# A fixed order for the opening loads of a projection, attention and gating kernel, with another order of its weight blocks

**Profiler page.** The page is one execution under the profiler, slowest core; times in us unless marked ns, Lnnn a source line. Parts: engine busy times, 40 slices in busy tenths (PEclk is TensorE's granted clock), DMA queues, the critical chain, the costliest instruction groups (busy, mean ns, idle before and its releaser), DMA issues.

```text
span 514.9 us, 10005 instructions; the slowest of 8 cores (509.0 to 514.9 us)
## 1 busy us (share of the span) xinstructions
PE 486.0 (94%) x3361; PEld 242.7 (47%) x3417; DVE 316.5 (61%) x468; ACT 326.3 (63%) x555; POOL 173.3 (34%) x221
## 2 busy tenths in 40 slices
PE   4789998899999999999999999999999999999994
PEld 1657553344554445444454445444454445444441
DVE  0757874573486457562694637763586547856776
ACT  1444346785769576867668665866569665737843
POOL 0320231471325212560226410372115833344114
PEclk8789999799999999999999999999999999999998
DMA  7999699039313921476224830557024421130125
GB/s 200 323 329 332 191 198 299 32 32 250 129 44 121 215 108 48 145 151 155 83 91 157 201 127 1 204 108 262 1 83 158 89 83 63 50 135 2 43 82 205
DMA packets 44115, 71.16 MB, mean 138 GB/s; under 512 B 27552, under 2 KB 27680, under 8 KB 44064
## 3 DMA queue, kind: packets, MB, share of 16 engines
q1 hardware_dynamic: 42768, 68.37, 44.0%
q0 software_dynamic: 1152, 2.10, 2.8%
q10 hardware_dynamic: 144, 0.05, 0.1%
HBM read 49.53 MB, written 16.78 MB: 129 GB/s over the span
## 4 chain that ended last, share of the span: by engine, by line
PE 88%; ACT 3%; issue 3%; DMA 2%; DVE 2%; POOL 0%; DVEq 0%; SPq 0%; POOLq 0%; ACTq 0%
PE pp L580 43%; PE pp L849 20%; PE pp L653 8%; PE pp L788 3%; PE pp L622 3%; DMA xa<-x 2%; PE pp L740 2%; PE pp L783 2%; PE pp L564 2%; PE pp L637 1%; PE pp L698 1%; PE pp L745 1%; PE pp L547 1%; PE pp L923 1%; ACT PT L751 1%
## 5 line engine op out<-in xcount | busy, mean ns | idle before, releaser
L580 PE MATMUL pp<-xT,w_fm 128*128 128x512 bf16 x1025 | 234.2, 381 | 3.3 <-issue 1.1
L580 PEld LDWEIGHTS pp<-xT,w_fm 128*128 128x128 bf16 x1056 | 102.2, 98 | 124.7 <-issue 4.9
L849 PE MATMUL pp<-w_out_bf,mixT 128*128 128x512 bf16 x490 | 116.7, 384 | 2.5 <-issue 1.8
L841 POOL TENSOR_TENSOR xe<-xe,bout_sb 128x1024 f32<-128x1024 f32 x28 | 66.7, 2384 | 90.1 <-DVE mixT L709 24.9
L849 PEld LDWEIGHTS pp<-w_out_bf,mixT 128*128 128x128 bf16 x512 | 48.7, 99 | 58.9 <-issue 4.1
L853 DVE TENSOR_TENSOR xe<-pp,xe 128x512 f32<-128x512 f32 x56 | 38.4, 687 | 36.0 <-PE pp L849 34.0
L751 ACT ACTIVATE PT<-pp 128x1536 bf16<-128x1536 f32 x32 | 46.3, 1446 | 18.7 <-PE pp L745 18.6
L653 PE MATMUL pp<-w_vs,xT 128*128 128x512 bf16 x222 | 51.5, 379 | 0.1
L864 DVE SCALAR_TENSOR_TENSOR xe<-xe,st_fr,gf_sb 128x1024 f32<-128x1024 f32 x28 | 36.5, 1303 | 13.0 <-POOL st_fr L862 11.3
L858 ACT ACTIVATE junk<-xe 128x1024 bf16<-128x1024 f32 x28 | 29.7, 1060 | 21.9 <-DVE xe L853 21.0
L808 ACT ACTIVATE LR<-pp,esink 128x128 f32<-128x128 f32 x128 | 36.4, 374 | 10.5 <-PE pp L788 10.5
(11 more groups left out here) (90 smaller groups left out, 572.5 us busy)
## 6 DMA issues: line engine op xcount, KB each, us to landing
xa<-x SPq DMA_DIRECT2D x32, 512.0 KB, 7.0
xe<-x SPq DMA_DIRECT2D x28, 512.0 KB, 3.6
out<-xe SPq DMA_DIRECT2D x28, 512.0 KB, 2.8
xe<-w_in SPq DMA_DIRECT2D x12, 512.0 KB, 12.1
mixT<-w_in SPq DMA_DIRECT2D x10, 512.0 KB, 13.7
w_out_bf<-w_out POOLq DMA_DIRECT2D x8, 256.0 KB, 10.8
out<-xa SPq DMA_DIRECT2D x3, 512.0 KB, 2.8
LR<-sgu_wT SPq DMA_DIRECT2D x1, 512.0 KB, 10.2
```

Source lines behind the costliest of these rows:

```text
L580: ins = e.matmul(bank(h), lhsT=w_fm[:, FM.index(cb), k, :], rhs=xT[:, xb, k, :], start=(k == 0), stop=(k == 7))
L841: G.op("pool", lambda e: e.tensor_tensor(out=buf[:, s, :], in0=buf[:, s, :], in1=bout[:], op=ALU.add), reads=["c_bout"], writes=[key], cos ...
L849: ins = e.matmul(bank(h), lhsT=mixT[:, mb, ec, tt * 128:(tt + 1) * 128], rhs=w_out[:, ec, cols], start=(ec == 0), stop=(ec == 7))
```

**Old kernel.**

| what | value |
|---|---|
| median of 3 runs | 513.61 us (513.36 to 514.09) |
| the profiled execution | 516.48 us, its slowest core's span 514.9 us |
| spans of the cores | 509.0 to 514.9 us, core 0 the slowest |
| PE busy | 486.0 us, 94% |
| ACT busy | 326.3 us, 63% |
| DVE busy | 316.5 us, 61% |
| POOL busy | 173.3 us, 34% |
| share of PE in the chain that ended last | 88% |
| transfers | 71.16 MB, mean 138 GB/s |

**Task.**

```python
def reference(x, norm_g, w_in, b_in, attn_sinks, sgu_ln_g, sgu_ln_b, sgu_w, sgu_b, w_out, b_out, final_norm_g):
    for l in range(DEPTH):                                          # DEPTH = 1
        h = rmsnorm(x, norm_g[l])
        proj = jnp.einsum('bsd,de->bse', h, w_in[l]) + b_in[l]      # 1024 -> 2816
        q, k, v, z_a, u_s, v_s, z_s = jnp.split(proj, split_points, axis=-1)
        attn = banded_sink_attention(q, k, v, attn_sinks[l]) * jax.nn.silu(z_a)   # window 128, 8 q heads, 2 kv heads
        u_s = jax.nn.gelu(u_s, approximate=False)
        v_s = jax.nn.gelu(v_s, approximate=False)
        # layernorm of v_s, then per chunk of 128 rows a masked 128x128 product per head, times u_s
        sgu = chunked_spatial_gating(u_s, v_s, sgu_w[l], sgu_b[l], sgu_ln_g[l], sgu_ln_b[l]) * jax.nn.silu(z_s)
        mixed = jnp.concatenate([attn, sgu], axis=-1)
        x = x + jnp.einsum('bse,ed->bsd', mixed, w_out[l]) + b_out[l]
    return rmsnorm(x, final_norm_g)
```

**Modification.** The 22 blocks are renumbered and come in the order u, v_s, z_s, z_a, q, k, v; the columns and biases on the host follow. All the weights lie in one tile, w_all. Operations of the opening (priority of -0.5 or less) and all transfers are exempt from the jitter, the four x tiles of stage 0 are issued one behind the other with the weights behind them, and the four x tiles of stage 1 are issued beside blocks 18 to 21, the last, instead of 6 to 9. The constants are issued at fixed places between the blocks. In stage 0 it is now u, and no longer q, that is computed tile by tile as the x tiles arrive, in the four banks Q, and q that is computed in whole groups of 512 rows. STIR goes from 16 to 32 products of zeros at the start.

```diff
--- before.py
+++ after.py
@@ -21,12 +21,10 @@
 
 
 NCB = 22
-CB_Q, CB_K, CB_V, CB_U, CB_VS, CB_ZS, CB_ZA = 0, 4, 5, 6, 10, 14, 18
-
-FM = [0, 1, 2, 3, 4, 6, 7, 8, 9, 14, 15, 16, 17, 18, 19, 20, 21]
-
-
-PA_G, PA_BIAS, PA_ID, PA_W = 0, 8, 25, 89
+CB_U, CB_VS, CB_ZS, CB_ZA, CB_Q, CB_K, CB_V = 0, 4, 8, 12, 16, 20, 21
+
+
+PA_G, PA_BIAS, PA_ID, PA_W = 0, 8, 30, 94
 PB_SINK, PB_LNB, PB_LNG, PB_BV, PB_MK, PB_MC, PB_W = 0, 4, 8, 12, 140, 332, 396
 
 
@@ -34,9 +32,12 @@
 BLK_X, BLK_Y, BLK_Z = (0, 2), (1, 4), (3, 5)
 
 
-X1_AFTER = (6, 7, 8, 9)
-
-STIR = (16, 3)
+X1_AFTER = (18, 19, 20, 21)
+W_OUT_AFTER = 19
+SMALL_AFTER = {"bvs": 0, "pb": 4, "wT": 8, "bsB": 9}
+
+STIR = (32, 3)
+OPENING = -0.5
 PH_GELU, PH_SILU, PH_EXP = 0, 1, 2
 PH_FUNC = (AF.Gelu, AF.Silu, AF.Exp)
 LAT = 0.10
@@ -138,7 +139,8 @@
 
         rng = np.random.default_rng(seed)
         for o in graph.ops:
-            o.prio += JITTER * rng.uniform(-1.0, 1.0) if seed else 0.0
+            by = JITTER * rng.uniform(-1.0, 1.0) if seed else 0.0
+            o.prio += by if o.prio > OPENING and o.dsem is None else 0.0
 
     def run(self):
         ops = self.g.ops
@@ -396,9 +398,7 @@
         def sem(name):
             return es.enter_context(nc.semaphore(name))
 
-        w_fm = sb("w_fm", [128, 17, 8, 128], BF16)
-        w_vs = sb("w_vs", [128, 8, 512], BF16)
-        w_v = sb("w_v", [128, 8, 128], BF16)
+        w_all = sb("w_all", [128, NCB, 8, 128], BF16)
         w_out = sb("w_out_bf", [128, 8, D], BF16)
         xa = sb("xa", [128, 4, D], F32)
         xe = sb("xe", [128, 4, D], F32)
@@ -470,12 +471,16 @@
             return lambda e: e.activation(out=dmy[:, 1:2], in_=dmy[:, 0:1], func=func)
 
 
+        w_op, x_op = {}, {}
+
         def load_xa(st, tt):
-            after = [w_op[X1_AFTER[tt] - 1]] if st == 1 else [w_op[NCB - 1]] if st == 2 else ()
+            after = [w_op[X1_AFTER[tt] - 1]] if st == 1 else [w_op[NCB - 1]] if st == 2 else [x_op[0, tt - 1]] if tt else ()
             o = G.op("sp", lambda e: e.dma_start(out=xa[:, tt, :], in_=x_d[(4 * st + tt) * 128:(4 * st + tt + 1) * 128, :]),
-                 reads=[("w_out", 7)] if st == 2 else [], writes=[("xa", tt)], cost=0.5, dsem=d_xa[tt], kb=512, prio=st - 1.5 + 0.01 * tt, after=after)
-            if st == 1:
+                     reads=[("w_out", 7)] if st == 2 else [], writes=[("xa", tt)], cost=0.5, dsem=d_xa[tt], kb=512,
+                     prio=st - 1.5 + 0.01 * tt, after=after)
+            if st == 1 and X1_AFTER[tt] < NCB:
                 w_op[X1_AFTER[tt]].after += (o,)
+            x_op[st, tt] = o
 
         for tt in range(4):
             load_xa(0, tt)
@@ -487,24 +492,16 @@
 
         mix32 = mixT[:].bitcast(F32).rearrange("p a b c -> p (a b c)")
 
-        w_op = {}
-
         def load_w(cb):
             i = cb % 8
             if i < 4:
-                stage, key, s = xe[:, i, :], [("xe", i)], d_xe[i]
+                stage, key, sm = xe[:, i, :], [("xe", i)], d_xe[i]
             else:
-                stage, key, s = mix32[:, (i - 4) * D:(i - 3) * D], [("mst", i - 4)], d_st[i - 4]
-            o = G.op("sp", lambda e: e.dma_start(out=stage, in_=win_d[cb]), writes=key, cost=0.5, dsem=s, kb=512,
-                     prio=-1.4 + 0.01 * cb, after=[w_op[cb - 1]] if cb else ())
+                stage, key, sm = mix32[:, (i - 4) * D:(i - 3) * D], [("mst", i - 4)], d_st[i - 4]
+            o = G.op("sp", lambda e: e.dma_start(out=stage, in_=win_d[cb]), writes=key, cost=0.5, dsem=sm, kb=512,
+                     prio=-1.4 + 0.01 * cb, after=[w_op[cb - 1] if cb else x_op[0, 3]])
             w_op[cb] = o
-            if cb in FM:
-                dst = w_fm[:, FM.index(cb), :, :]
-            elif cb == CB_V:
-                dst = w_v[:]
-            else:
-                dst = w_vs[:, :, (cb - CB_VS) * 128:(cb - CB_VS + 1) * 128]
-            src = stage.rearrange("p (k c) -> p k c", k=8)
+            dst, src = w_all[:, cb, :, :], stage.rearrange("p (k c) -> p k c", k=8)
             gb = gcol.unsqueeze(2).to_broadcast([128, 8, 128])
             fn = lambda e: e.tensor_tensor(out=dst, in0=src, in1=gb, op=ALU.mult)
             G.op({"dve": (1.22, fn), "pool": (2.6, fn)}, None, reads=key + ["c_gcol"], writes=[("w", cb)], prio=-1.0 + 0.01 * cb, port=True)
@@ -528,7 +525,7 @@
             fa = lambda e: e.activation(out=xn[:, tt % 3, :], in_=xa[:, tt, :], func=AF.Copy, scale=st_rs[:, par, tt:tt + 1])
             fd = lambda e: e.tensor_scalar(out=xn[:, tt % 3, :], in0=xa[:, tt, :], scalar1=st_rs[:, par, tt:tt + 1], scalar2=None,
                                            op0=ALU.mult)
-            G.op({"act": (1.16, fa), "dve": (0.85, fd)}, None, reads=[("xa", tt), ("rs", par, tt)], writes=[("xn", tt % 3)],
+            G.op({"act": (1.16, fa), "dve": (0.76, fd)}, None, reads=[("xa", tt), ("rs", par, tt)], writes=[("xn", tt % 3)],
                  prio=(st - 0.9 if st > 1 else -2.0) + 0.01 * tt, port=True)
             if st + 1 < NS:
                 load_xa(st + 1, tt)
@@ -555,44 +552,41 @@
                  None, uses=[h], writes=[("xT", xb, tt)], prio=(st - 0.79 if st else -3.0) + 0.04 * tt)
             return made
 
-        def q_first(cb, dst, key, prio):
-
-            h = Bank("Q")
+        def by_tile(cb, h, prio):
+
             for tt in range(4):
                 def mm(e, tt=tt):
                     for k in range(8):
-                        ins = e.matmul(bank(h)[:, tt * 128:(tt + 1) * 128], lhsT=w_fm[:, FM.index(cb), k, :],
+                        ins = e.matmul(bank(h)[:, tt * 128:(tt + 1) * 128], lhsT=w_all[:, cb, k, :],
                                        rhs=xT[:, 0, k, tt * 128:(tt + 1) * 128], start=(k == 0), stop=(k == 7))
                     return ins
-                G.op("pe", mm, reads=[("xT", 0, tt), ("w", cb)], writes=[("q0", cb, tt)], cost=0.47, alloc=() if tt else [h],
+                G.op("pe", mm, reads=[("xT", 0, tt), ("w", cb)], writes=[("u0", cb, tt)], cost=0.47, alloc=() if tt else [h],
                      uses=[h] if tt else (), prio=prio, mode="full")
-            bias = bias_fm[:, FM.index(cb):FM.index(cb) + 1]
-            G.op({"dve": (0.745, lambda e: e.tensor_scalar(out=dst, in0=bank(h), scalar1=bias, scalar2=None, op0=ALU.add)),
-                  "act": (0.69, lambda e: e.activation(out=dst, in_=bank(h), func=AF.Identity, bias=bias))},
-                 None, uses=[h], reads=["c_biasfm"] + [("q0", cb, tt) for tt in range(4)], writes=[key], prio=prio)
 
         def fm_group(st, cb, dst, key, func, prio):
-            h = Bank("P")
+            first = st == 0 and cb in range(CB_U, CB_U + 4)
+            h = Bank("Q" if first else "P")
             xb = st % 2
 
             def mm(e):
                 for k in range(8):
-                    ins = e.matmul(bank(h), lhsT=w_fm[:, FM.index(cb), k, :], rhs=xT[:, xb, k, :], start=(k == 0), stop=(k == 7))
+                    ins = e.matmul(bank(h), lhsT=w_all[:, cb, k, :], rhs=xT[:, xb, k, :], start=(k == 0), stop=(k == 7))
                 return ins
             ph = None if func is None else 3 * st + (PH_GELU if func == AF.Gelu else PH_SILU)
-            if st == 0 and cb < CB_K:
-                return q_first(cb, dst, key, prio)
             pre = st == NS - 1 and func == AF.Silu
-            G.op("pe", mm, reads=[("xT", xb, t) for t in range(4)] + [("w", cb)], cost=1.73, alloc=[h], prio=prio, mode="full",
-                 gate=None if pre else ph)
-            bias = bias_fm[:, FM.index(cb):FM.index(cb) + 1]
+            if first:
+                by_tile(cb, h, prio)
+            else:
+                G.op("pe", mm, reads=[("xT", xb, t) for t in range(4)] + [("w", cb)], cost=1.73, alloc=[h], prio=prio, mode="full",
+                     gate=None if pre else ph)
+            bias = bias_fm[:, cb:cb + 1]
             if pre:
 
                 i = cb - CB_ZS
                 if i < 4:
                     mem, old = xT[:, 1 - xb, 2 * i:2 * i + 2, :].rearrange("p a b -> p (a b)"), [("xT", 1 - xb, t) for t in range(4)]
                 else:
-                    mem, old = w_fm[:, i - 4, :, :].rearrange("p a b -> p (a b)"), [("w", CB_Q + i - 4)]
+                    mem, old = w_all[:, CB_Q + i - 4, :, :].rearrange("p a b -> p (a b)"), [("w", CB_Q + i - 4)]
                 mem = mem.bitcast(F32)
                 G.op({"dve": (0.745, lambda e: e.tensor_scalar(out=mem, in0=bank(h), scalar1=bias, scalar2=None, op0=ALU.add)),
                       "act": (0.69, lambda e: e.activation(out=mem, in_=bank(h), func=AF.Identity, bias=bias))},
@@ -604,7 +598,8 @@
                       "act": (0.69, lambda e: e.activation(out=dst, in_=bank(h), func=AF.Identity, bias=bias))},
                      None, uses=[h], reads=["c_biasfm"], writes=[key], prio=prio)
             else:
-                G.op("act", lambda e: e.activation(out=dst, in_=bank(h), func=func, bias=bias), uses=[h], reads=["c_biasfm"],
```

(32 more changed lines are left out.)

**After the run.** Faster: a run takes 0.67% less time than it did.

The changed kernel takes 509.86 us (median of 5 runs, 508.86 to 511.14) where the kernel before takes 513.36 us (5 runs): a ratio of 0.9933, 95% interval 0.9910 to 0.9956. That is 3.5 us less. The kernel before was run again beside each group of variants, at 513.81 and 513.27 us, and each ratio is to the one beside it. The profiled execution of the changed kernel took 508.86 us, with a slowest core of 507.3 us. The median core span fell from 510.8 to 506.4 us.

The account below looks back on a forecast made before the run. The prediction took PE to bound the kernel, and summed 3.9 + 3.7 - 3.5 = 4.1 us less to 509.5 us, 8 times in 10 between 504.5 and 515 us.

Parts of the forecast that it names:

- The term between 70 and 110 us: Stage 0's attention, 80 to 110 us: stage 1's q, k, v products fill it, half of 7.4 us back, 3.7 us.
- The term behind v_s: Near 35 us, after v_s: PE needs z_s, gated behind the GELU phase, and idles some 3.5 us, added time.
- The term near 30 to 37 us: Weights arrive about as fast as PE uses them: the 2.06 us stall and slow products after it go, 3.9 us saved.
- The opening: Before the first x tile's work at 15.37 us: 16 more zero products fill 3 to 6 us of idling, counted as nothing.

**Why the prediction came out right, and where its terms were off.**

The forecast was 509.5 us from three terms: 3.9 us saved near 30 to 37 us, 3.7 us saved between 80 and 110 us, 3.5 us added behind v_s. The measured 509.86 us is close to it, but through terms that were off in both directions: that the sum comes within 0.4 us is luck. The direction, and one of the three mechanisms, were right.

**The main cause.** PE lost less time in the first 100 us: by the medians of the cores 21.0 us against 27.1 us, idle time, discarded products and half-clock time together. Two stretches carry this. Between 70 and 100 us the loss fell from 5.8 to 0.5 us, and between 15 and 30 us from 4.8 to 1.8 us. Between 30 and 70 us 2.9 us were given back as new waits. The count is larger than the gain of 3.5 us; see what stays open. No single step of the change has the gain: late x rows alone, 0.27%; x tiles in order alone, 0.03%, which is nothing; 16 more zeros alone, nothing. Beyond the late x rows, the block order and the order of the x tiles bring something only together:

| late x rows of stage 1, and | ratio to before | lost 15-30 us | lost 30-70 us | lost 70-100 us |
|---|---|---|---|---|
| neither (kernel before, 16 zeros) | 0.9973 | 4.8 | 6.9 | 0.0 |
| new block order (changed, x tiles in the old order) | 0.9980 | 4.5 | 3.9 | 0.9 |
| x tiles in order (changed, old block order) | 0.9973 | 4.7 | 4.7 | 0.4 |
| both (changed) | 0.9933 | 1.8 | 4.6 | 0.5 |

The intervals are 0.9958 to 0.9988, 0.9967 to 0.9993, 0.9954 to 0.9991 and 0.9910 to 0.9956. The first row also lacks the added zeros and the exemption from the jitter. The 15 us from 15 to 30 us, in which the first x tiles become products, are what both are needed for.

**The term between 70 and 110 us** had the right mechanism and was set too low. The prediction said that late x rows leave stage 1's products to fill stage 0's attention, and gave half of 7.4 us back. By the count of lost time it was worth 5.3 us on the median core. Before, on core 3, PE in time order:

```profile
83.31 0.39 PE L740 MATMUL pp<-qT,kT 64*128 64x256 bf16 x4 [0.79 <-ACT PT L751]
...
88.21 0.43 PE L783 MATMUL pp<-PT,v_r 64*64 64x256 bf16 x4 [1.90 <-DVE mixT L819]
...
89.78 5.40 PE L849 MATMUL pp<-w_out_bf,mixT 128*128 128x512 bf16 x15
```

Several waits of at most 1.90 us follow each other, the granted clock halves to 1.2 GHz at 87.0 us, within the last of them, and 15 products take 5.40 us, 0.36 each where 0.22 is the full-speed pace. With these gaps filled by discarded products the clock stayed at 2.4 GHz and the kernel took 0.25% less: that is the clock's part. The rest of the 5.3 us is that the waits themselves are gone. The late rows alone don't keep this, though: put into the kernel before, they emptied this stretch of loss, but 5.2 us of new loss stood near 50 us, and 0.27% of the time was gained. The Trainium skill says in "TensorE: Matmul & The Clock Gate", section "What's actually happening", that the throttled state is the default and activity releases it; by that rule the traces agree, since the clock fell after such waits and not where products filled them.

**The term behind v_s**, 3.5 us of idling near 35 us because z_s must wait for the GELU phase, was too high and its reason only partly right. The changed kernel, core 3, PE in time order, from the opening to behind v_s:

```profile
10.54 0.61 PE L544 MATMUL pp<-pack_a_sb,xn 128*128 128x128 bf16 x8 [0.31 <-DVE xn L526]
12.39 0.61 PE L544 MATMUL pp<-pack_a_sb,xn 128*128 128x128 bf16 x8 [0.60 <-DVE xn L526]
15.59 0.61 PE L544 MATMUL pp<-pack_a_sb,xn 128*128 128x128 bf16 x8 [1.94 <-DVE xT L551]
17.27 0.61 PE L544 MATMUL pp<-pack_a_sb,xn 128*128 128x128 bf16 x8 [0.42 <-DVE xT L551]
...
33.64 3.63 PE L573 MATMUL pp<-xT,w_all 128*128 128x512 bf16 x16
37.66 3.82 PE L573 MATMUL pp<-xT,w_all 128*128 128x512 bf16 x16 [0.39 <-DVE w_all L506]
41.97 3.61 PE L573 MATMUL pp<-xT,w_all 128*128 128x512 bf16 x16 [0.50 <-DVE w_all L506]
46.58 8.79 PE L573 MATMUL pp<-xT,w_all 128*128 128x512 bf16 x40 [1.00 <-DVE vs_f L653]
```

and ACT, the last GELU and the first SiLU:

```profile
46.53 0.63 ACT L655 ACTIVATE vs_f<-vs_f 128x512 f32<-128x512 f32 x1 [9.43 <-DVE vs_f L653]
...
48.58 1.25 ACT L601 ACTIVATE zsT<-pp,pack_a_sb 128x512 bf16<-128x512 f32 x2
```

The phase gate holds ACT, and PE hardly. The last GELU waits 9.43 us for the fourth addition, which DVE's program has behind weight casts, at 45.75 us, 12.6 us after its products. PE goes on at 33.64 us: three runs of 16 products end in free banks before ACT's first SiLU at 48.58 us. It waits 0.39 and 0.50 us for weight casts and 1.00 us for that last addition. On the median core the loss from 30 to 50 us rose by 1.3 us, from 1.1 to 2.4, and the clock did not fall. The prediction missed the 1.6 us more between 50 and 70 us. On core 3 the waits there are 0.86 us for a normalised x tile of stage 1, 0.62 us for ACT in the attention, 0.53 us for a weight cast and 0.34 us for DVE. Whether the block order keeps this cheap is not shown: with q, k, v first and all else as changed, PE idles 3.00 us in one piece at 50 us and the clock falls behind it on six cores, and yet that kernel lost 4.7 us from 30 to 70 us, where the changed one lost 4.6.

**The term near 30 to 37 us** was wrong. The 2.06 us stall and the half clock behind it were read off core 0 alone; the other cores of the same execution ran from 30 to 50 us at a granted clock of 1.00 and lost 0.5 to 1.7 us there. A stall alone, of 1.51 us, stands on core 6 too, at 28.79 us, and stalls of 0.71 and 0.91 us on two cores of the changed kernel. On core 0 the stretch did get better, from 4.5 to 2.2 us lost; on the median core it got 1.3 us worse. The step that failed is taking one core's stall as the kernel's; what the stall itself is, the last section says.

**The opening** was counted as worth nothing, "the x tiles still end it". For the 16 added zeros that is right: 16 more in the kernel before, ratio 0.9991 (0.9975 to 1.0008), and 16 fewer in the changed one, 0.9911 against 0.9933 with overlapping intervals. But the prediction never asked in which order x tiles arrive. Before, the scheduler's jitter had them issued 3, 2, 0, 1 while the engines begin with tile 0. The four transposes of core 3 were at 12.96, 16.19, 20.32 and 22.77 us, the first and the last of them:

```profile
12.96 1.01 PE L547 MATMUL pp<-pack_a_sb,xn 128*128 128x128 bf16 x8 [5.89 <-DVE xn L529]
...
22.77 0.61 PE L547 MATMUL pp<-pack_a_sb,xn 128*128 128x128 bf16 x8
```

Now they are at 10.54, 12.39, 15.59 and 17.27 us. This, with the block order that goes with it, is the 3.0 us less from 15 to 30 us, which the prediction had at nothing. With the old issue order put back in the changed kernel, 0.5% of the time is lost again. With the new issue order alone in the kernel before, nothing is gained: DVE's next instruction is a weight cast, it waits 5.50 us for that block, and PE has a product with it ahead of the second transpose, which comes at 15.9 us or later on every core. The Trainium skill says in "TensorE: Matmul & The Clock Gate", section "Architectural detail: the array is 16× 32×32, not 1× 128×128", under engine queue depths, that DVE works its queue strictly first in, first out; the 5.50 us before a cast, with a normalised x tile's work behind it, agree.

**What stays open.** What is left of the span when the lost time of the first 100 us is taken off should be the same in both kernels, and is some 2 us longer after the change (485.2 against 483.0 us on the median core); 0.4 us of that is a longer way from PE's last product to the end, the rest is not located, and the way of counting half-clock time may hold part of it. The exemption from the jitter, the placing of the constants, and early x rows within the new block order were not tried by themselves. The scheduler orders the later stages anew with every change of block order or x rows, and the old block order also took the tile-by-tile products away from the first blocks, so the 0.4% that it shows holds for the two orders that it made, not for block orders in general.

**What to carry to other kernels.**

An instruction order made by a simulator ties each engine's program to one arrival order. Change the order of transfers and of the instructions that wait for them together: here either alone brought nothing, and both together 0.4%. Keep independent products for the place where gaps would otherwise come close together, and look where the waits go: late x rows alone only moved them from near 87 us to near 50 us. Read a term of a prediction from several cores: what one of eight shows is not yet the kernel's.

**What the runs showed of the hardware.**

Removing half clock can be worth less than its length suggests: in the opening of the kernel before, 3.4 us or more of it went on every core when 16 more zero products ran, for no measurable time (ratio 0.9991, 0.9975 to 1.0008), while 6.8 us of it near 87 us were worth 0.25%.

Short waits can be enough for the clock to fall. It fell near 87 us after waits of 0.17, 0.79, 0.44 and 0.34 us and within one of 1.90 us (kernel before, core 3). A wait of 1.94 us between products of zeros and transposes, near 14 us in the changed kernel, was followed by no fall on core 3, and by 3.4 us of half clock from 16.9 us on core 5, with the same wait.

PE can stop where its program has no wait: 2.06 us on core 0 of the kernel before, at 30.42 us, and 1.60 us on core 3 of the changed kernel with the old x order, at 30.11 us, both while the transfers ran at full share. The rows of PE name no cause, but the packets of the DMA queues do point at one. The ten profiled kernels have 18 such stops of over 0.7 us, and each ends 1.24 to 1.57 us after a packet of 16 KB of the kind "instruction" on queue 8 has ended. On core 0 that packet ran from 30.05 to 30.93 us, and PE went on at 32.48; on core 3, which has no such stop, it had ended at 25.6 us. But core 5 has one that ended at 28.8 us and no stop. So PE seems to wait there for its own instructions, which come late while the weights are transferred. No run tests this.
